# Choosing each expert's tokens in two halves of the sequence, on 32 partitions, with a merge

## The chip, the core and the metric

The kernel runs on one core of one Trainium2 chip. The metric is the device time of one execution in microseconds. Three executions of the kernel before took 2032.78, 2034.25 and 2040.07 us; their median is 2034.25.

## What is computed

One encoder block. 16 learned meta tokens are put ahead of 1024 tokens of width 1024, so the sequence has L = 1040 rows. First come a normalization, a projection, differential attention, a pooling mixer and an output projection. Then comes the part that matters here, a mixture of 16 experts in which every expert chooses its own tokens:

```python
cap = EXPERT_CAPACITY_FACTOR * L // N_EXPERTS          # 2 * 1040 // 16 = 130
aff = softmax(h @ w_router, axis=-1)                   # 1040 tokens x 16 experts
gates, idx = lax.top_k(swapaxes(aff, 1, 2), cap)       # per expert: 130 largest of 1040
xg = h[idx]
a = silu(xg @ w_gate) * (xg @ w_up)
y = (a @ w_down) * gates[..., None]
out = zeros(L, D).at[idx].add(y)                       # the order of the 130 does not matter
```

The meta tokens are dropped at the end. Everything is float32.

## The kernel before

The kernel is written out by hand for five engines, each with its own instruction stream, and semaphores between them. Every engine carries out its stream in the order of the program; a `link` is a semaphore wait of an engine for its own last instruction.

The attention half runs to about 560 us. Then a loop over NT = 9 tiles of P = 128 tokens (the last has 16) multiplies by w_out (L1522), adds the residual (VectorE, L1197), normalizes (L1203), transposes (L1500), multiplies by the router's weights (L1510), and SyncE writes h and its normalized form to the DRAM tensors `sums` and `table`.

Routing follows, at about 665 us, with nothing of the experts' products beside it:

- TensorE transposes the logits of the nine tiles into PSUM, tokens on partitions (L1536). VectorE and ScalarE make the softmax over the 16 experts (L1208 to L1214, L878).
- TensorE transposes the affinities back, so that each expert is a partition (L1541), and VectorE copies the 16 x 1040 out of PSUM as `affT` (L1216).
- VectorE finds the 130 largest in ROUNDS = 17 rounds of eight: MAX8 (L1220) finds eight values, FIND_INDEX8 (L1221) their positions, MATCH_REPLACE8 (L1223) overwrites them with -1. Each is one pass over the 1040 columns, and each is linked. The last round has no replacement, so there are 50 passes.
- The positions are cast to float32 (L1224). Four transposes (L1545) put the first 128 and the last CAPX = 2 entries of positions and gates on partitions, and four VectorE copies (L1228) bring them to `idx` and `gat`, each with an increment of `route_ready`.
- GpSimd and TensorE wait for `route_ready` to reach 4 (L628, L1616). GpSimd gathers the rows of expert 0 from `table` with two indirect DMAs (L605, L607), and those of expert 1 as soon as the buffers are free. TensorE transposes them (L1560, L1561).

While the search runs, ScalarE has already cut the first four weight units into a high part (L887). VectorE cuts their low part (L1235) right behind L1228, in program order.

Then 16 experts follow, in which TensorE multiplies by w_gate, w_up and w_down (L1587, L1590), SyncE streams the weights through four buffers (L427), and GpSimd gathers and scatters. At the end the sums are copied to the output (L495).

The regions of SBUF are shared by hand. `tmp_r` holds the logits, the affinities and the sorted lists in this phase; in the attention it is used by other tiles. `g2`, the gain of the second normalization, is loaded by SyncE at L449 when the attention's last product is done, ahead of the loads for the tiles (L456 to L466).

## Time and profile before

| | us |
|---|---|
| median of three runs | 2034.25 |
| the profiled execution, its own time | 2033.44 |
| its span in the trace | 2031.7 |
| TensorE busy | 1810.5 (89%) |
| VectorE busy | 1552.2 (76%) |
| ScalarE busy | 1313.9 (65%) |
| GpSimd busy | 840.5 (41%) |
| mean granted clock of TensorE | 0.953 |

The busy shares are means over stages with different limits, so the stage that the change touches has to be read by itself: in the 40 slices of the page (50.8 us each) it lies in slices 14 and 15, counted from 1. The groups of instructions give the mean of one instruction and what ended the idle time ahead of it; the timeline gives the order of single instructions; the windows give each engine's busy time and TensorE's granted clock, 1.00 for 2.4 GHz and 0.50 for 1.2 GHz.

### The profile page before, as it was taken

The numbers are of one execution on the slowest core, as the hardware profiler recorded it, in microseconds if no ns is written. First come the engines' busy times: TensorE is split into PE (matmuls) and PEld (weight loads), VectorE is DVE, ScalarE is ACT, GpSimd is POOL, SyncE is SP. The second block draws the span as 40 slices with busy tenths as digits, with TensorE's granted clock in tenths as the row PEclk, the third lists the DMA queues.
The fourth block names the chain that finished last, engine by engine and source line by source line (L and its number), as shares of the span: only waits on it lengthen the run. The fifth ranks groups of instructions, "written<-read, shape, count | busy, mean of one in ns | idle before, by whom it ended". The sixth has DMA issues, their size and how long they took to land.

```text
span 2031.7 us, 37674 instructions
## 1 busy us (share of the span) xinstructions
PE 1810.5 (89%) x15654; PEld 1611.5 (79%) x15654; DVE 1552.2 (76%) x1558; ACT 1313.9 (65%) x1736; POOL 840.5 (41%) x578
## 2 busy tenths in 40 slices
PE   4999869999689119899999999999999999999994
PEld 3798747676545009799999999999999999999994
DVE  5139977888763876688888888888888888888882
ACT  5126666777622206677877877877877877878772
POOL 1045640000021024636556556455466465465351
PEclk9999989999889559899999999999999999999997
DMA  5012284241154226799999999999999999999994
GB/s 191 15 49 78 89 177 128 59 90 54 42 176 168 86 93 219 263 344 326 354 331 352 352 326 351 354 324 348 353 327 349 353 325 351 355 324 353 344 321 125
DMA packets 243177, 488.56 MB, mean 240 GB/s; under 512 B 9296, under 2 KB 28368, under 8 KB 242816
## 3 DMA queue, kind: packets, MB, share of 16 engines
q1 hardware_dynamic: 233920, 456.33, 63.3%
q0 software_dynamic: 9088, 29.83, 6.8%
q8 instruction: 124, 2.03, 0.4%
q14 instruction: 45, 0.37, 0.1%
HBM read 456.31 MB, written 34.01 MB: 241 GB/s over the span
## 4 chain that ended last, share of the span: by engine, by line
PE 72%; DVE 12%; ACT 6%; issue 5%; POOL 3%; DMA 2%; SPq 0%; DVEq 0%; ACTq 0%; POOLq 0%
PE PS L1587 34%; PE PS L1590 16%; PE PS L1522 3%; PE PS L1365 3%; PE PS L1350 3%; PE PS L1441 2%; PE PS L1389 2%; DVE tmp_r L1090 2%; PE PS L1421 2%; ACT w_hi L887 2%; PE PS L1404 2%; PE PS L1575 1%; PE PS L1560 1%; POOL act_f L639 1%; DMA w_out_r<-in_w_out 1%
## 5 line engine op out<-in xcount | busy, mean ns | idle before, releaser
L1235 DVE TENSOR_TENSOR w_lo<-raw,w_hi 128x2048 bf16<-128x2048 f32 x384 | 917.6, 2396 | 193.0 <-ACT w_hi L887 192.9
L887 ACT ACTIVATE w_hi<-raw 128x2048 fp32r<-128x2048 f32 x384 | 731.3, 1909 | 40.2 <-PE PS L1590 36.4
L1587 PE MATMUL PS<-x_hl,w_hi 128*128 128x260 f32 x4096 | 618.6, 293 | 4.9 <-DVE gate_s L1242 2.5
L1587 PEld LDWEIGHTS PS<-x_hl,w_hi 128*128 128x128 f32 x4096 | 523.0, 190 | 5.9 <-DVE w_lo L1235 2.9
L639 POOL TENSOR_TENSOR act_f<-silu,up_s 128x260 f32<-128x260 f32 x128 | 194.6, 1521 | 383.7 <-issue 370.4
L1590 PE MATMUL PS<-x_bf,w_lo 128*128 128x130 bf16 x4096 | 329.4, 222 | 0.0
L1587 PE MATMUL PS<-a_hl,w_hi 128*128 128x260 f32 x2048 | 308.5, 293 | 0.0
L1587 PEld LDWEIGHTS PS<-a_hl,w_hi 128*128 128x128 f32 x2048 | 261.2, 189 | 0.7 <-DVE w_lo L1235 0.2
L1590 PEld LDWEIGHTS PS<-x_bf,w_lo 128*128 128x128 bf16 x4096 | 239.3, 98 | 26.4
L642 POOL TENSOR_TENSOR a_hl<-act_f,a_hl 128x260 fp32r<-128x260 f32 x128 | 177.3, 1386 | 116.0 <-ACT a_hl L910 116.0
L896 ACT ACTIVATE low_sum<-PS 128x260 f32<-128x260 f32 x320 | 122.7, 383 | 132.5 <-PE PS L1590 131.9
L640 POOL TENSOR_TENSOR a_bf<-silu,up_s 128x260 bf16<-128x260 f32 x128 | 185.0, 1445 | 0.0
L1590 PE MATMUL PS<-a_bf,w_lo 128*128 128x130 bf16 x2048 | 164.2, 222 | 0.0
L1590 PEld LDWEIGHTS PS<-a_bf,w_lo 128*128 128x128 bf16 x2048 | 119.1, 98 | 12.0
L625 POOL TENSOR_TENSOR out_r<-out_r,hp_r 128x1024 f32<-128x1024 f32 (+1 forms) x9 | 21.5, 2388 | 212.0 <-DMA hp_r<-sums 211.9
L910 ACT ACTIVATE a_hl<-act_f 128x260 fp32r<-128x260 f32 x128 | 53.0, 414 | 84.7 <-POOL act_f L639 84.7
L1365 PE MATMUL PS<-hT_hi,w_in_hi 128*128 128x346 f32 (+1 forms) x288 | 98.8, 343 | 2.9 <-issue 2.9
L768 ACT ACTIVATE aT_hi<-PS 128x384 fp32r<-128x384 f32 (+1 forms) x108 | 49.5, 458 | 70.5 <-PE PS L1404 69.6
L605 POOL DMA_INDIRECT xg<-table,idx x16 | 45.6, 2848 | 117.2 <-DVE gat L1228 93.4
L1389 PE MATMUL PS<-stk 128*128 128x348 f32 (+1 forms) x432 | 85.8, 348 | 9.2 <-DMA stk<-parts 4.8
L1365 PE MATMUL PS<-hT_lo,w_in_hi 128*128 128x346 f32 (+1 forms) x288 | 93.2, 324 | 0.0
L1365 PE MATMUL PS<-hT_hi,w_in_lo 128*128 128x346 f32 (+1 forms) x288 | 93.0, 323 | 0.0
(160 smaller groups left out, 2508.3 us busy)
## 6 DMA issues: line engine op xcount, KB each, us to landing
raw<-in_w_gate SPq DMA_DIRECT2D x64, 2048.0 KB, 11.6
raw<-in_w_up SPq DMA_DIRECT2D x64, 2048.0 KB, 9.8
raw<-in_w_down SPq DMA_DIRECT2D x64, 2048.0 KB, 8.9
stk<-parts POOLq DMA_DIRECT2D x24, 520.0 KB, 9.5
w_raw<-in_w_in SPq DMA_DIRECT2D x12, 512.0 KB, 4.4
parts<-stage SPq DMA_DIRECT2D x16, 346.0 KB, 3.0
w_out_r<-in_w_out SPq DMA_DIRECT2D x2, 2048.0 KB, 19.8
sums<-out_half SPq DMA_DIRECT2D x16, 256.0 KB, 2.0
```

The costliest lines, as they stand in the source:

```text
L639: pool.tensor_tensor(act_f[u][:], gate[:], up_s[u][:], ALU.mult).then_inc(a_pool, 1)
L640: pool.tensor_tensor(a_bf[e % 2][:, fs, :], gate[:], up_s[u][:], ALU.mult).then_inc(a_pool, 1)
L642: pool.tensor_tensor(a_hl[e % 2][:, fs, CAP:2 * CAP], act_f[u][:], a_hl[e % 2][:, fs, 0:CAP].bitcast(F32), ALU.subtract).then_inc(a_pool, 1)
L887: act.activation(w_hi[n % CUT][:], raw[g % RAW][:, :, 256 * u:256 * u + 256], ACT.Copy).then_inc(hi_ready, 1)
L896: act.activation(low_sum[g % 2][:], PS[:, b:b + 2, CAP:2 * CAP], ACT.Copy).then_inc(part_ready, 1)
L1235: dve.tensor_tensor(w_lo[n % CUT][:], raw[g % RAW][:, :, 256 * u:256 * u + 256], w_hi[n % CUT][:].bitcast(F32), ALU.subtract).then_inc(lo_ ...
L1350: ins = pe.matmul(PS[0:R, t % 4, :], h, w[:, k, :], start=k == 0 and n == 0, stop=k == KD - 1 and n == 2)
L1365: ins = pe.matmul(PS[:, i % 4, 0:WID[c]], w, h, start=k == 0 and n == 0, stop=k == KD - 1 and n == 2)
L1389: ins = pe.matmul(PS[0:R, 3 * m + c, 0:CHW], stk[b][:, m, n, P * q:P * q + R], stk[b][:, m, 2, CHS * c:CHS * c + CHW], start=n == 0, stop= ...
L1522: ins = pe.matmul(PS[0:R, 2 * (t % 2) + half, :], mixT[:, k, P * t:P * t + R], w_out_sb[half][:, k, :], start=k == 0, stop=k == HEADS - 1)
L1587: pe.matmul(PS[:, bank, 0:2 * CAP], hi[:, k, cols], of_hl[:, k, :], start=begins and k == 0, stop=False, skip_group_check=True)
L1590: ins = pe.matmul(PS[:, bank, 0:CAP], lo[:, k, cols], of_bf[:, k, :], start=False, stop=ends and k == KD - 1, skip_group_check=True)
```

## The change

The tokens are split in half A (tiles 0 to 3, 512 tokens) and half B (tiles 4 to 8, 528 tokens). The nine tiles go to ten slots so that slots 2n and 2n+1 hold a tile of A and one of B; slot 8 has no tile and is set to -1. One transpose now turns a pair of slots, 32 rows, so that `affT` has 32 partitions (16 experts in half A, 16 in half B) and 528 columns. The rounds are the same 17 passes on that shape, and give for every expert a list of 136 from A and one from B, each from largest to smallest.

The 130 largest of both are, for i from 0 to 129, the larger of A[i] and B[129 - i]. Eight products with two slices of the identity in place of four transposes bring both lists to partitions, B's shifted by two so that a reversal of 128 partitions and one of 2 align them; VectorE copies them out (`both`), two products with a reversed identity `rev` turn B's part, and five VectorE operations choose. The reversed identity is a new block of the constants, loaded by SyncE behind `g2`. `route_ready` is now told twice instead of four times.

```diff
--- before.py
+++ after.py
@@ -63,6 +63,16 @@
 PADW = 8
 LP = L + 2 * PADW
 ROUNDS = -(-CAP // 8)
+PAIRS = NT - NT // 2
+HALF_A = P * (NT - PAIRS)
+HALF_B = L - HALF_A
+
+
+def half_slot(t):
+
+    return 2 * t if t < NT - PAIRS else 2 * (t - NT + PAIRS) + 1
+
+
 SLOT = 8 * 512
 FT = FF // P
 RAW, CUT = 4, 4
@@ -115,7 +125,8 @@
 C_EDGE = 3 * P
 C_COS = C_EDGE + GROUPS * 16
 C_SIN = C_COS + L
-C_END = C_SIN + L
+C_REV = C_SIN + L
+C_END = C_REV + P
 
 
 def constants():
@@ -123,6 +134,7 @@
     c = np.zeros((P, C_END), np.float32)
     p = np.arange(P)
     c[p, C_ID + p] = 1.0
+    c[p, C_REV + P - 1 - p] = 1.0
     c[:, C_BLK:C_BLK + P] = (p[:, None] // DH == p[None, :] // DH) / DH
     c[:, C_ONE:C_ONE + P] = 1.0 / DV
     t = np.arange(L)
@@ -219,12 +231,16 @@
         hn = [cut(out_r, (4 + i) * D, D) for i in (0, 1)]
         hnT = [cut(out_r, (6 + i) * D, D, a=KD) for i in (0, 1)]
         g2 = out_r[:, 8 * D:9 * D]
-        affT = trig_r[0:E, D:D + L]
+        affT = trig_r[0:2 * E, D:D + HALF_B]
 
         lgT = tmp_r[0:E, 0:NT * P]
-        lg = cut(tmp_r, NT * P, NT * E, a=NT)
-        mv, mif, mi = (tmp_r[0:E, at:at + 8 * ROUNDS] for at in (1500, 1700, 1900))
+        lg = cut(tmp_r, NT * P, 2 * PAIRS * E, a=2 * PAIRS)
+        mv, mif, mi = (tmp_r[0:2 * E, at:at + 8 * ROUNDS] for at in (1500, 1700, 1900))
         mi = mi.bitcast(U32)
+        both = tmp_r[:, 2100:2100 + 8 * E].rearrange("p (r s e) -> p r s e", r=2, s=4)
+        rev = tmp_r[:, 2300:2300 + P]
+        lost = tmp_r[:, 2500:2500 + 2 * E].rearrange("p (r e) -> p r e", r=2)
+        step = tmp_r[:, 2600:2600 + 2 * E].rearrange("p (r e) -> p r e", r=2)
 
         raw = [at(f"raw{i}", i * 4 * SLOT, [KD, 512]) for i in range(RAW)]
         w_hi = [at(f"w_hi{i}", RAW * 4 * SLOT + i * 2 * SLOT, [KD, 256], F32R) for i in range(CUT)]
@@ -276,7 +292,7 @@
         nb = sb("nb", [P, 2, 2])
         zs = sb("zs", [P, 2, 4, 2])
         rl = sb("rl", [P, 2])
-        sm = sb("sm", [P, 3, NT])
+        sm = sb("sm", [P, 3, 2 * PAIRS])
         idx = sb("idx", [P, 2, E], I32)
         gat = sb("gat", [P, 2, E])
 
@@ -319,9 +335,10 @@
             sem(n) for n in ("wo_done", "h2_ready", "ssq2", "var2", "std2", "hn_ready", "hn_tr",
                              "hnT_ready", "rout_done", "lgT_ready"))
         s_sums, s_table = [sem("s_sums0"), sem("s_sums1")], [sem("s_table0"), sem("s_table1")]
-        lg_tr, lg_sub, lg_exp, aff_ready, aff_tr, ids_ready, ids_tr, route_ready = (
+        lg_tr, lg_sub, lg_exp, aff_ready, aff_tr, ids_ready, ids_tr, both_ready, turned, route_ready = (
             sem(n) for n in ("lg_tr", "lg_sub", "lg_exp", "aff_ready", "aff_tr", "ids_ready",
-                             "ids_tr", "route_ready"))
+                             "ids_tr", "both_ready", "turned", "route_ready"))
+        s_rev = sem("s_rev")
         s_w = [sem(f"s_w{i}") for i in range(RAW)]
         s_gath, s_gathx, xg_tr, x_ready, xl_ready = (
             sem(n) for n in ("s_gath", "s_gathx", "xg_tr", "x_ready", "xl_ready"))
@@ -393,7 +410,7 @@
                 sp.dma_start(wr[:], w_router[0].rearrange("(k p) e -> p k e", p=P)).then_inc(s_small, 16)
             sp.wait_ge(wv_lo_pool, 2)
             sp.wait_ge(wv_lo, 2)
-            sp.dma_start(trig_r[:], consts[:, C_COS:C_END]).then_inc(s_trig, 16)
+            sp.dma_start(trig_r[:], consts[:, C_COS:C_REV]).then_inc(s_trig, 16)
 
             def load_w_out(half):
                 sp.dma_start(w_out_sb[half], w_out[0].rearrange("(k p) n -> p k n", p=P)[:, :, 512 * half:512 * half + 512]
@@ -447,6 +464,7 @@
             load_gate_up(0, 3)
             sp.wait_ge(pv_third, 3 * TRIOS)
             sp.dma_start(g2, ln2_g[0, :].partition_broadcast(P)).then_inc(s_g2, 16)
+            sp.dma_start(rev, consts[:, C_REV:C_END]).then_inc(s_rev, 16)
 
             def load_hx(t):
                 b = t % 2
@@ -625,7 +643,7 @@
                 pool.tensor_tensor(hx[b][0:R, :], hx[b][0:R, :], hp_r[b][0:R, :], ALU.add).then_inc(h_ready, 1)
             for s in (*s_table, *s_sums):
                 pool.wait_ge(s, 16 * (NT // 2 + (s in (s_table[0], s_sums[0]))))
-            pool.wait_ge(route_ready, 4)
+            pool.wait_ge(route_ready, 2)
 
             def hidden(e, i):
 
@@ -1205,15 +1223,18 @@
 
 
             dve.wait_ge(lg_tr, 1)
-            lp = PS[:, 7, 0:NT * E].rearrange("p (t e) -> p t e", t=NT)
+            slots = 2 * PAIRS
+            lp = PS[:, 7, 0:slots * E].rearrange("p (t e) -> p t e", t=slots)
             link(dve.tensor_reduce(sm[:, 0, :], lp, AX.X, ALU.max))
-            dve.tensor_tensor(lg, lp, sm[:, 0, :].unsqueeze(2).broadcast_to([P, NT, E]), ALU.subtract).then_inc(lg_sub, 1)
+            dve.tensor_tensor(lg, lp, sm[:, 0, :].unsqueeze(2).broadcast_to([P, slots, E]), ALU.subtract
+                              ).then_inc(lg_sub, 1)
             dve.wait_ge(lg_exp, 1)
             link(dve.tensor_reduce(sm[:, 1, :], lg, AX.X, ALU.add))
             link(dve.reciprocal(sm[:, 2, :], sm[:, 1, :]))
-            dve.tensor_tensor(lg, lg, sm[:, 2, :].unsqueeze(2).broadcast_to([P, NT, E]), ALU.mult).then_inc(aff_ready, 1)
+            link(dve.tensor_tensor(lg, lg, sm[:, 2, :].unsqueeze(2).broadcast_to([P, slots, E]), ALU.mult))
+            dve.memset(lg[:, slots - 2, :], -1.0).then_inc(aff_ready, 1)
             dve.wait_ge(aff_tr, 1)
-            link(dve.tensor_copy(affT, PS[0:E, 0:3, :].rearrange("p b n -> p (b n)")[:, 0:L]))
+            link(dve.tensor_copy(affT, PS[0:2 * E, 0:2, :].rearrange("p b n -> p (b n)")[:, 0:HALF_B]))
 
             for r in range(ROUNDS):
                 best = mv[:, 8 * r:8 * r + 8]
@@ -1223,9 +1244,15 @@
                     link(dve.match_replace(affT, best, affT, -1.0))
             dve.tensor_copy(mif, mi).then_inc(ids_ready, 1)
             dve.wait_ge(ids_tr, 1)
-            for n, (dst, rows) in enumerate(((idx[:, 0, :], P), (gat[:, 0, :], P), (idx[0:CAPX, 1, :], CAPX),
-                                             (gat[0:CAPX, 1, :], CAPX))):
-                dve.tensor_copy(dst, PS[0:rows, 4, n * E:(n + 1) * E]).then_inc(route_ready, 1)
+            dve.tensor_copy(both, PS[:, 4, 0:8 * E].rearrange("p (r s e) -> p r s e", r=2, s=4)).then_inc(both_ready, 1)
+            dve.wait_ge(turned, 1)
+            turn = PS[:, 5, 0:4 * E].rearrange("p (r s e) -> p r s e", r=2, s=2)
+            dve.tensor_tensor(gat[:], both[:, :, 1, :], turn[:, :, 1, :], ALU.max).then_inc(route_ready, 1)
+            dve.tensor_tensor(lost, both[:, :, 1, :], turn[:, :, 1, :], ALU.is_lt)
+            link(dve.scalar_tensor_tensor(out=step, in0=turn[:, :, 0, :], scalar=float(HALF_A), in1=both[:, :, 0, :],
+                                          op0=ALU.add, op1=ALU.subtract))
+            link(dve.tensor_tensor(step, step, lost, ALU.mult))
+            dve.tensor_tensor(idx[:], step, both[:, :, 0, :], ALU.add).then_inc(route_ready, 1)
 
 
             def cut_lo(n):
@@ -1533,17 +1560,28 @@
             pe.wait_ge(lgT_ready, NT)
             pe.wait_ge(pad_set, 1)
             for t in range(NT):
-                ins = pe.transpose(PS[:, 7, t * E:(t + 1) * E], lgT[:, P * t:P * t + P], ident[0:E, 0:E])
+                at = half_slot(t) * E
+                ins = pe.transpose(PS[:, 7, at:at + E], lgT[:, P * t:P * t + P], ident[0:E, 0:E])
             ins.then_inc(lg_tr, 1)
             pe.wait_ge(h2_ready, NT)
             pe.wait_ge(aff_ready, 1)
-            for t in range(NT):
-                ins = pe.transpose(PS[0:E, t // 4, (t % 4) * P:(t % 4) * P + P], lg[:, t, :], ident)
+            for n in range(PAIRS):
+                ins = pe.transpose(PS[0:2 * E, n // 4, (n % 4) * P:(n % 4) * P + P],
+                                   lg[:, 2 * n:2 * n + 2, :].rearrange("p t e -> p (t e)"), ident)
             ins.then_inc(aff_tr, 1)
             pe.wait_ge(ids_ready, 1)
-            for n, (src, at, rows) in enumerate(((mif, 0, P), (mv, 0, P), (mif, P, CAPX), (mv, P, CAPX))):
-                ins = pe.transpose(PS[0:rows, 4, n * E:(n + 1) * E], src[:, at:at + rows], ident[0:E, 0:E])
+            first, second = ident[0:2 * E, 0:E], ident[0:2 * E, E:2 * E]
+            for n, (src, of, main, rest) in enumerate((
+                    (mif, first, 0, P), (mv, first, 0, P), (mif, second, CAPX, 0), (mv, second, CAPX, 0))):
+                pe.matmul(PS[:, 4, n * E:(n + 1) * E], src[:, main:main + P], of, start=True, stop=True)
+                ins = pe.matmul(PS[0:CAPX, 4, (4 + n) * E:(5 + n) * E], src[:, rest:rest + CAPX], of,
+                                start=True, stop=True)
             ins.then_inc(ids_tr, 1)
+            pe.wait_ge(s_rev, 16)
+            pe.wait_ge(both_ready, 1)
+            pe.matmul(PS[:, 5, 0:2 * E], rev, both[:, 0, 2:4, :].rearrange("p s e -> p (s e)"), start=True, stop=True)
+            pe.matmul(PS[0:CAPX, 5, 2 * E:4 * E], rev[0:CAPX, P - CAPX:P],
+                      both[0:CAPX, 1, 2:4, :].rearrange("p s e -> p (s e)"), start=True, stop=True).then_inc(turned, 1)
 
 
             def x_transposes(e, b):
@@ -1613,7 +1651,7 @@
                     if n in (0, 1) and e == E - 1:
                         y_transposes(E - 2, n)
 
-            pe.wait_ge(route_ready, 4)
+            pe.wait_ge(route_ready, 2)
             for b in range(3):
                 x_transposes(0, b)
             for e in range(E + 1):
```

## Rows read from the trace of the kernel before

**Rows 1.** The page: span, and 40 slices of VectorE, GpSimd and TensorE's granted clock.

```profile
span 2031.7 us, 37674 instructions
...
DVE  5139977888763876688888888888888888888882
...
POOL 1045640000021024636556556455466465465351
PEclk9999989999889559899999999999999999999997
```

**Rows 2.** Busy time by engine: start:end, length, PE, PEld, DVE, ACT, POOL, clock, DMA.

```profile
680.00:685.00 5.00, 0.00 (x0) 0.00 (x0) 4.86 (x7) 0.00 (x0) 0.00 (x0) 0.50 0.01 2
920.00:960.00 40.00, 40.00 (x426) 38.11 (x425) 34.38 (x26) 30.81 (x37) 29.34 (x17) 1.00 0.90 320
```

**Rows 3.** VectorE's groups from 555 to 740 us, shapes kept apart: busy, mean ns.

```profile
L1220 DVE MAX8 tmp_r<-trig_r 16x8 f32<-16x1040 f32 x17 | 20.9, 1232 | 0.6
L1221 DVE FIND_INDEX8 tmp_r<-tmp_r,trig_r 16x8 uint32<-16x1040 f32 x17 | 20.8, 1223 | 0.0
L1223 DVE MATCH_REPLACE8 trig_r<-tmp_r,trig_r 16x1040 f32<-16x1040 f32 x16 | 19.4, 1213 | 0.0
...
L1203 DVE SCALAR_TENSOR_TENSOR out_r<-out_r,st 128x1024 f32<-128x1024 f32 x8 | 10.3, 1285 | 0.3
...
L1203 DVE SCALAR_TENSOR_TENSOR out_r<-out_r,st 16x1024 f32<-16x1024 f32 x1 | 1.3, 1273 | 0.0
...
L1216 DVE COPY trig_r<-PS 16x1040 f32<-16x1040 f32 x1 | 1.2, 1228 | 2.3 <-PE PS L1541 2.3
...
L1209 DVE TENSOR_REDUCE sm<-PS 128x9 f32<-128x144 f32 x1 | 0.3, 309 | 3.1 <-PE PS L1536 3.1
...
L1187 DVE MEMSET tmp_r<- 16x112 f32 x1 | 0.2, 152 | 0.0
```

**Rows 4.** Timeline ahead of the search: start us, us, engine, line, operation, count.

```profile
665.06 0.61 PE L1510 MATMUL PS<-out_r,wr 128*16 128x16 f32 x16 [0.37 <-ACT out_r L850]
...
665.93 1.14 PE L1536 MATMUL PS<-cst,tmp_r 16*128 16x16 f32 x9 [0.26 <-ACT tmp_r L856]
...
669.19 2.08 PE L1541 MATMUL PS<-cst,tmp_r 128*16 128x128 f32 x9 [2.12 <-DVE tmp_r L1214]
```

**Rows 5.** Timeline from the end of the search to the first transposes of expert 0.

```profile
738.28 0.45 PE L1545 MATMUL PS<-cst,tmp_r 16*128 16x16 f32 x4 [67.02 <-DVE tmp_r L1224]
738.77 0.17 DVE L1228 CAST idx<-PS 128x16 int32<-128x16 f32 x1 [0.54 <-PE PS L1545]
...
739.10 8.88 DVE L1235 TENSOR_TENSOR w_lo<-raw,w_hi 128x2048 bf16<-128x2048 f32 x4
740.04 8.90 POOL L605 DMA_INDIRECT xg<-table,idx  x1 [93.44 <-DVE gat L1228]
...
755.87 0.45 PE L1560 MATMUL PS<-cst,xg 128*128 128x128 f32 x1 [17.14 <-DMA xgx<-table,idx]
```

**Rows 6.** Timeline: the second gather, and the first expert products after each of two pauses.

```profile
760.99 0.97 POOL L605 DMA_INDIRECT xg<-table,idx  x1 [10.84 <-PE PS L1561]
...
761.92 2.10 PE L1587 MATMUL PS<-x_hl,w_hi 128*128 128x260 f32 x8 [1.22 <-DVE x_hl L1270]
...
827.74 2.10 PE L1587 MATMUL PS<-x_hl,w_hi 128*128 128x260 f32 x8 [1.22 <-DVE x_hl L1270]
```

**Rows 7.** Busy time by engine in the microseconds in which the granted clock rises.

```profile
767.00:768.00 1.00, 1.00 (x11) 1.00 (x10) 0.01 (x1) 0.42 (x2) 0.00 (x0) 0.86 0.00 0
...
832.00:833.00 1.00, 1.00 (x13) 0.96 (x13) 0.00 (x0) 0.04 (x1) 0.00 (x0) 0.93 0.99 385
```

**Rows 8.** Timeline where the added DMA would be issued.

```profile
562.13 0.35 SPq L449 DMA_DIRECT2D out_r<-in_ln_g  x1
...
570.05 4.96 POOL L625 TENSOR_TENSOR out_r<-out_r,hp_r 128x1024 f32<-128x1024 f32 x2 [156.89 <-DMA hp_r<-sums]
...
580.29 1.23 DVE L1197 TENSOR_TENSOR out_r<-PS,out_r 128x1024 f32<-128x1024 f32 x1 [4.26 <-issue]
```

## The prediction

> **What bounds the kernel now.** I read the page's slices first. In slices 14 and 15 VectorE works on (8 and 7 tenths) while GpSimd stands at 0 and 2 and TensorE's granted clock is at 5 tenths, its lower level of 1.2 GHz [rows 1]. The windows say it sharply: from 680 to 685 us VectorE is busy for 4.86 of 5 us, every other engine for 0.00, and the DMA share is 0.01 [rows 2]. So in this stretch one engine is the whole kernel, and nothing prefetched is still on its way. The groups by line name the work: 17 MAX8, 17 FIND_INDEX8 and 16 MATCH_REPLACE8 on 16 partitions x 1040, of 1232, 1223 and 1213 ns [rows 3]; they are 61.1 us together (20.9 + 20.8 + 19.4). The timeline shows who waits behind them: four transposes (L1545), four small copies (L1228), then the first gather of GpSimd (idle 93.44 us before it), then the transposes of expert 0 at 755.87 [rows 5]. After the first two experts TensorE is busy for 40.00 of 40 us at the full 2.4 GHz [rows 2]. It has no slack to give back, so an earlier start of the experts is an earlier end, microsecond for microsecond.
>
> **The change part by part.** The sum is made against the profiled execution's own 2033.4 us (span 2031.7 [rows 1] and 1.7 around it). The median of the runs is 2034.25, 0.8 above.
>
> Searches. The rounds stay 17, since one half may hold all 130 winners; what shrinks is each pass, from 1040 columns to 528 (half A, 512 tokens, is padded). A pass costs a part per column and a fixed part. The reduce of 144 columns took 309 ns [rows 3]; between it and MAX8 lie 896 columns and 923 ns, 1.03 ns a column; between it and the 1024-column multiply-add (1285 ns) 1.11. I take 1.04, close to MAX8's own row, so 512 columns fewer are 0.533 us a pass, and 50 x 0.533 = 26.7 us. Bounds: if the whole 309 ns of that small row were fixed, a column costs (1232 - 309) / 1040 = 0.89 ns and the passes give 22.7; if nothing is fixed, 1.18 ns and 30.3. That there are 32 partitions instead of 16 I cost at nothing: the same multiply-add took 1285 ns on 128 partitions and 1273 on 16 [rows 3]. No row has MAX8 on 32, which is a rival below.
>
> Copy out of PSUM (L1216). It was 1.23 us for 1040 columns [rows 3]; with 528 it loses 0.53.
>
> Transposes of the affinities. Nine took 2.08 us at the lower clock [rows 4], 0.23 each; five remain: 0.92 off. The total taken off the path is 26.7 + 0.5 + 0.9 = 28.1.
>
> Softmax. Ten slots instead of nine are 16 more columns in each of five operations: 5 x 0.017 = 0.1. The memset of the empty slot with -1 is new and stands on the path: 0.15, as the one of 112 columns [rows 3], and a wait: 0.2 in all.
>
> Products in place of transposes after the search. Four transposes took 0.45 [rows 5]. Now there are eight products with a slice of the identity. A product of fp32 is issued twice: the last tile's router shows 16 instructions for its eight, 0.61 us together with narrow weights of 16 columns, 0.038 each [rows 4]. With weights of 128 columns nine transposes took 1.14, 0.127 each [rows 4]. Four of the eight have 128 weight columns and four have two, so 8 x 0.127 + 8 x 0.038 = 1.3, which is 0.9 more than before. Bounds: all 16 at 0.038 give 0.6 (+0.2), all at 0.26 (twice the wide row) 4.2 (+3.7); I am nearer the lower, since both kinds have a row. In Terms of "TensorE: Matmul & The Clock Gate" the Trainium skill says that a transpose in transpose mode is four times as fast as plain handling of FP32. That speaks against this step. The router's rows here show a factor of two in instructions and nothing larger; if each of the eight cost four times a transpose's 0.127, an estimate by that page, they would take 4.1 and the kernel would end 2.8 us later than my sum.
>
> The merge. New on the path are: the copy `both` of 128 columns, 0.28 (128 columns at 1.04 ns and 0.15 fixed); two hand-offs to and from TensorE at 0.04, as from 738.73 to 738.77 [rows 5]; the two products that reverse half B, four instructions, 2 x 0.127 + 2 x 0.038 and some 0.2 until the last has drained, 0.5; and five VectorE operations on 32 columns in place of four on 16. The old four took 0.33 together, from 738.77 to 739.10 [rows 5], as nothing linked them. Of the new five, three are linked: 0.17 + 3 x 0.21 = 0.8, so +0.5. Sum of the merge: 0.28 + 0.08 + 0.5 + 0.5 = 1.4. Bounds 0.8 (nothing drains, links free) and 2.5 (0.3 for each linked operation, double for the products). The two results are told by two increments; the later one, idx, is VectorE's last before L1235, as before, so the gather meets the same neighbour.
>
> Added in all: 0.1 + 0.2 + 0.9 + 1.4 = 2.6 us. Net: 28.1 - 2.6 = **25.5 us off**.
>
> What hides the rest. The load of the reversed identity (64 KB) is queued on SyncE behind g2 at 562.13 and ahead of the loads of hx and hp. It costs one issue, some 0.4 us, before GpSimd's addition at 570.05, whose two results (4.96 us) are there at 575.0; VectorE takes the first only at 580.29 [rows 8]. So 5 us of slack cover it, and if the cover were gone it would cost 0.4. The reverse is there 140 us before its use, and TensorE's added wait for it is free. ScalarE's cutting of the first weights and their DMAs are over by 680 [rows 2], while the new end of the search is near 712: nothing else is late next. L1235, four times, follows the routing at once, and GpSimd's first gather takes 8.90 us beside it against 0.97 for the second [rows 5, 6]. This is untouched.
>
> TensorE's clock. The pause is 25 us shorter, but at its end the clock is still at 1.2 GHz. It rose 5.4 us after the first expert product in one place (761.92 to 767.28) and 4.4 in the other (827.74 to 832.14) [rows 6, 7], where 0.86 and 0.93 are the means of a microsecond that begins at 0.5 and ends at 1. A rise later or earlier by 1 to 2 us costs at most half of that, so +-1 us each.
>
> **The rivals.**
> The clock. The rise is not tied to a number of products: the two above came after unequal amounts of work. With the start moved by 25 us both may land worse, or a third dip may open between the first two experts, where TensorE already waits. Three such microseconds at half speed in each of three places: 2008 + 4.5 = 2012. In "What's actually happening" of "TensorE: Matmul & The Clock Gate" the Trainium skill holds that this point depends on where the first product happens to lie, which would allow it either sign.
> The first experts eat a part. Ahead of 827.74 TensorE pauses once more and its clock falls again [rows 6, 7], so the first two experts are not bound by it alone. If a wait there were set by absolute time (a DMA), the gain would be cut; against this, the loads there are issued by events that all move with the search. Price 8 us: 2016.
> The searches cost by partitions. If MAX8 and its kin serve 32 partitions in twice the time of 16, a pass of 528 costs 1.25 us instead of 1.23. Then the gain of 26.7 turns into a loss of about 1, the added 2.6 stay, the copy and the transposes give 1.4, and the kernel ends at 2033.4 + 1.0 + 2.6 - 1.4 = 2036, slower than before. This decides as soon as a pass gives less than (2.6 - 1.4) / 50 = 24 ns. Against it stand the two multiply-adds on 16 and 128 partitions; for it, only that no search row on more partitions exists.
> The gather slips ahead. If GpSimd's first gather came before L1235 it would take about 1 us instead of 8.9 and the kernel would end near 2000. Against it: GpSimd starts 0.9 us after its release, and VectorE begins L1235 at once.
> The change doing other than it says would show as passes on 1040 columns, or as fewer than 17 rounds; the code leaves no room for either.
>
> **How the numbers follow.** 2033.4 - 25.5 = 2007.9; I forecast 2008 us. Chances: the forecast within its bounds 0.80, clock 0.08, first experts 0.06, partitions 0.03, gather 0.03. The range takes in the bounds: 30.3 for the passes with the cheap ends (0.2 + 0.8 in place of 2.3) gives 2033.4 - 30.4 = 2003; 22.7 with the dear ends of 3.7 and 2.5 gives 2033.4 - (22.7 + 1.4 - 0.3 - 6.2) = 2015.8, for which I take 2015, as not all end dear together. Half a per cent is about what a measurement of this kernel can tell from no change, 10 us: faster by more needs a time under 2024, which holds for all cases but the one of the partitions. Faster 0.95, the same 0.04, slower 0.01 (a loss over 10 us has no mechanism here).
>
> **What the profile after would show.** MAX8, FIND_INDEX8 and MATCH_REPLACE8 on 32 x 528 at 700, 690 and 680 ns; the small copy at 695; 16 TensorE instructions in about 1.3 us where L1545 was; from the last FIND_INDEX8 to the first L1235 about 3.4 us instead of 1.1; that L1235 near 713.6 instead of 739.10; the first gather again near 8.9; the first expert product near 736.4; the last stretch unchanged. I am wrong if the passes stay above 1 us, if the first expert's start moves but the end moves much less, or if the stretch from 762 to 830 takes more than 2 us longer.

## The result, and the profile after

The changed kernel took 2003.13 us (median of four, 1998.77 to 2007.89) beside 2035.45 for the one before (also the median of four). The ratio is 0.9839, 95% interval 0.9808 to 0.9870. Applied to the median of 2034.25 from which I started, that is 2001.5 us, some 33 us faster, where I had forecast 25.5 and a lower end of 2003. The profiled execution took 2001.01, its span fell from 2031.7 to 1999.2. The sign was right, the size was too small by 7 us.

The page of the kernel after, the same lines as before [rows 1]:

```profile
span 1999.2 us, 37703 instructions
...
DVE  5129987888774667888888888888888888888882
...
POOL 1045550000012025537547547546547556556351
PEclk7999989999879668999999999999999999999997
```

TensorE's low clock still lies in slices 14 and 15, but at 6 tenths each in place of 5, and VectorE's share there fell from 8 and 7 tenths to 6 and 6.

The groups of VectorE of the kernel after, beside [rows 3] (busy us, mean ns of one):

```profile
L1241 DVE MAX8 tmp_r<-trig_r 32x8 f32<-32x528 f32 x17 | 11.9, 699 | 0.6
L1242 DVE FIND_INDEX8 tmp_r<-tmp_r,trig_r 32x8 uint32<-32x528 f32 x17 | 11.7, 689 | 0.0
...
L1244 DVE MATCH_REPLACE8 trig_r<-tmp_r,trig_r 32x528 f32<-32x528 f32 x16 | 10.9, 680 | 0.0
...
L1237 DVE COPY trig_r<-PS 32x528 f32<-32x528 f32 x1 | 0.7, 696 | 1.4 <-PE PS L1569 1.4
```

The passes take 699, 689 and 680 ns in place of 1232, 1223 and 1213: 0.53 us less each, and 26.7 us together. 32 partitions cost nothing, which a run below (before_half) separates from the length. The copy out of PSUM fell from 1228 to 696 ns.

The timeline of the kernel after, beside [rows 4] and [rows 5]:

```profile
670.58 1.22 PE L1569 MATMUL PS<-cst,tmp_r 128*32 128x128 f32 x5 [2.34 <-DVE tmp_r L1235]
...
711.33 0.22 DVE L1245 CAST tmp_r<-tmp_r 32x136 f32<-32x136 uint32 x1
...
711.61 0.60 PE L1576 MATMUL PS<-cst,tmp_r 32*128 32x16 f32 x2 [39.80 <-DVE tmp_r L1245]
...
714.16 0.21 PE L1577 MATMUL PS<-cst,tmp_r 32*2 32x16 f32 x2
714.41 0.29 DVE L1247 COPY tmp_r<-PS 128x128 f32<-128x128 f32 x1 [2.86 <-PE PS L1577]
...
714.84 0.60 PE L1582 MATMUL PS<-tmp_r 128*128 128x32 f32 x2 [0.47 <-DVE tmp_r L1247]
...
715.67 0.19 DVE L1250 TENSOR_TENSOR gat<-tmp_r,PS 128x32 f32<-128x32 f32 x1 [0.98 <-PE PS L1583]
...
716.32 0.19 DVE L1255 TENSOR_TENSOR idx<-tmp_r 128x32 int32<-128x32 f32 x1
716.43 8.89 DVE L1262 TENSOR_TENSOR w_lo<-raw,w_hi 128x2048 bf16<-128x2048 f32 x4
717.38 2.29 POOL L623 DMA_INDIRECT xg<-table,idx  x1 [69.61 <-DVE idx L1255]
719.98 1.73 POOL L625 DMA_INDIRECT xgx<-table,idx  x1 [0.30 <-issue]
...
724.88 0.45 PE L1598 MATMUL PS<-cst,xg 128*128 128x128 f32 x1 [9.25 <-DMA xgx<-table,idx]
...
730.94 2.10 PE L1625 MATMUL PS<-x_hl,w_hi 128*128 128x260 f32 x8 [1.22 <-DVE x_hl L1297]
```

Three things stand here. The five transposes of the affinities took 1.22 us. The products by the identity ran from 711.61 to 714.37, 2.8 us, where I had 1.3, and the merge from 714.41 to 716.43. And GpSimd's first gather took 2.29 us in place of 8.90, beside the same four L1235 (L1262 now), so that the transposes of expert 0 began 8.45 us after the first of these and not 16.77.

The windows in which the granted clock rises, beside [rows 7]:

```profile
734.00:735.00 1.00, 1.00 (x9) 0.96 (x8) 0.00 (x0) 0.00 (x0) 0.00 (x0) 0.87 1.06 414
...
799.00:800.00 1.00, 1.00 (x11) 0.95 (x11) 0.00 (x0) 0.00 (x0) 0.00 (x0) 0.94 1.07 403
```

The means of 0.87 and 0.94 put the rises at 734.26 and 799.12, 3.3 us after the first product of each of the two stretches (730.94 and 795.82), against 5.4 and 4.4 before.

From the timelines of both kernels, the whole span in stretches (us):

| stretch | before | after | difference |
|---|---|---|---|
| start to the store of the last tile's table | 664.00 | 665.17 | +1.17 |
| store to the first L1235 (routing) | 75.10 | 51.26 | -23.84 |
| first L1235 to the first transposes of expert 0 (gather) | 16.77 | 8.45 | -8.32 |
| transposes to the first product | 6.05 | 6.06 | 0.0 |
| first product to the restart behind the second pause | 65.82 | 64.88 | -0.94 |
| restart to the transposes of the last y (L1575, main rows) | 1176.84 | 1176.38 | -0.46 |
| to the end | 27.1 | 27.0 | -0.1 |
| sum | 2031.7 | 1999.2 | -32.5 |

In the table the store is the issue of the DMA that writes the last tile to `table` (L480). So there are two gains, routing and gather, and I had forecast one of them. The small gain behind the first product (0.94 and 0.46) is that of one execution: in the second profile of the kernel after, the stretch from the first product to the restart took 65.9 us again.

### The profile page after: what moved, and what is told of

It is laid out like the page before. It is cut to its first block, busy times and chain, and to the rows that moved or that the text cites. A ratio compares the mean times of both kernels' runs of the same rounds, so it can differ in the third digit from the quotient of the medians.

```text
span 1999.2 us, 37703 instructions
## 1 busy us (share of the span) xinstructions
PE 1811.0 (91%) x15666; PEld 1611.8 (81%) x15666; DVE 1526.0 (76%) x1561; ACT 1313.3 (66%) x1736; POOL 835.0 (42%) x578
## 4 chain that ended last, share of the span: by engine, by line
PE 73%; DVE 11%; ACT 6%; issue 5%; POOL 2%; DMA 2%; SPq 0%; DVEq 0%; ACTq 0%; POOLq 0%
PE PS L1625 35%; PE PS L1628 16%; PE PS L1549 3%; PE PS L1392 3%; PE PS L1377 3%; PE PS L1468 2%; PE PS L1416 2%; DVE tmp_r L1108 2%; PE PS L1448 2%; ACT w_hi L905 2%; PE PS L1431 2%; PE PS L1613 1%; PE PS L1598 1%; POOL act_f L657 1%; DMA w_out_r<-in_w_out 1%
## 5 line engine op out<-in xcount | busy, mean ns | idle before, releaser
L1262 DVE TENSOR_TENSOR w_lo<-raw,w_hi 128x2048 bf16<-128x2048 f32 x384 | 917.5, 2396 | 193.1 <-ACT w_hi L905 193.0
L1122 DVE TENSOR_REDUCE mx<-PS 128x1 f32<-128x1044 f32 (+1 forms) x72 | 89.0, 1236 | 2.8 <-PE PS L1416 2.6
```

The lines of the kernel that those rows point to most:

```text
L1122: return count(dve.tensor_reduce(mx[0:R, s % 2, m:m + 1], PS[0:R, 3 * m:3 * m + 3, 0:CHW], AX.XY, ALU.max))
L1262: dve.tensor_tensor(w_lo[n % CUT][:], raw[g % RAW][:, :, 256 * u:256 * u + 256], w_hi[n % CUT][:].bitcast(F32), ALU.subtract).then_inc(lo_ ...
```

## The experiments

All kernels below were profiled once. The columns that carry the verdicts are taken from their timelines, since they leave out the attention, whose length scatters. Each ratio is against executions of before made beside that kernel, taken from all executions and not from the two medians; "one" marks a single execution, which the verdicts do not use. Where an edit changes the number of increments of `route_ready`, the counts that GpSimd and TensorE wait for change with it.

| kernel | store to first L1235 | first gather | store to first product | time, median us (ratio to before) |
|---|---|---|---|---|
| before | 75.10 | 8.90 | 97.9 | 2034.25 |
| before_again | 75.44 | 8.90 | 99.9 | 2032.76 (0.9990) |
| before_twoin | 75.58 | 8.90 | 99.0 | 2034.79 (1.0010) |
| before_link_early | 75.60 | 8.90 | 100.3 | 2041.85, one |
| before_own_wait | 75.75 | 2.29 | 91.1 | 2030.85, one |
| before_tail | 75.14 | 2.30 | 90.6 | 2024.15, one |
| before_wait | 75.58 | 2.42 | 92.6 | 2026.27 (0.9949) |
| before_hold | 78.85 | 1.09 | 90.8 | 2028.22 (0.9962) |
| before_half | 48.81 | 8.90 | 72.3 | 2008.69, one |
| after | 51.26 | 2.29 | 65.8 | 2003.13 (0.9839) |
| after_again | 50.81 | 2.29 | 65.5 | 1999.76 (0.9839) |
| after_third | 51.28 | 2.30 | 66.8 | 2001.58 (0.9830) |
| after_psum | 50.91 | 2.29 | 67.2 | 2003.28 (0.9861) |
| after_hold | 55.03 | 1.09 | 67.0 | 2003.14 (0.9836) |
| after_transposes | 49.74 | 2.30 | 66.2 | 2005.55 (0.9863) |
| after_transposes2 | 49.73 | 2.30 | 64.3 | 2003.29 (0.9830) |
| after_old_tail | 47.65 | 8.90 | 71.6 | 2003.64, one |

The first column still holds a part that the change does not touch: from the store to the first reduce of the softmax it was anything from 2.65 to 3.48 us. Counted from that reduce, the first L1235 came after 72.0 us in before and before_again and after 48.2 us in after, after_again and after_third, 23.8 us less.

From the first L1235 to the first product the six profiles with a gather of 8.90 us have 22.8 to 24.7 us (mean 23.8), the nine with 2.29 to 2.42 have 14.5 to 17.0 (mean 15.5). So the short gather is worth 8.3 us on average, and the two groups do not meet.

**Does it repeat?** Both kernels again, unchanged.

> The kernel before, unchanged, profiled a second time. The first gather of GpSimd took 8.90 us in the first profile of before (to 0.96 us after the last of four L1235) and 2.29 us in the profile of after (to 1.0 us after the first of four). Theory 1, the gain of 8.3 us there belongs to the code: the gather takes 8.9 us again here, and 2.3 again in the repetition of after. Theory 2, it is luck of one execution: it takes another multiple of 2.2 us here (2.3, 4.5, 6.7 or 8.9), and the time of single executions scatters by about as much. Time 2034 us by both, ratio to before 1.000 with +-0.003.

> The changed kernel, unchanged, profiled a second time. By theory 1 the first gather takes 2.3 us again and the time is 2003 us (ratio 0.984). By theory 2 the gather may take any of 2.3, 4.5, 6.7 or 8.9 us; over several executions the mean gain is nearer the 25 us of my sum than the 32 of the first comparison, so 2003 to 2009 us. The search and the merge (from the store of the last tile's table to the first L1235) take 51.3 us by both.

The times came out at 0.9990 (0.9971 to 1.0008) for before against itself, and 0.9839 (0.9805 to 0.9872) for after. In the timeline of before_again:

```profile
744.44 0.15 DVE L1228 COPY gat<-PS 2x16 f32<-2x16 f32 x1
744.52 8.87 DVE L1235 TENSOR_TENSOR w_lo<-raw,w_hi 128x2048 bf16<-128x2048 f32 x4
745.46 8.90 POOL L605 DMA_INDIRECT xg<-table,idx  x1 [93.78 <-DVE gat L1228]
```

8.90 us again, to the hundredth, and 2.29 again in after_again. It isn't luck of one execution (theory 2 falls); it belongs to the code. The scatter of single executions, 1998 to 2008 and 2029 to 2042 us, has another source: the store of the last tile's table lies anywhere from 660.4 to 669.6 in these profiles, whatever the kernel, and most of that arises between the attention's first product of scores (L1389 of before, at 279 to 281) and its last (532 to 539).

**Is the neighbour on VectorE the cause?** The hold, in both kernels:

```diff
             gather(0)
+            pool.memset(lamj[:, 0:1], 0.0).then_inc(written, 1)
             gather(1)
...
+            dve.wait_ge(written, 1)
             for n in range(CUT):
                 cut_lo(n)
```

> The kernel before, in which GpSimd sets one column behind its first two gather instructions and VectorE waits for that ahead of the first L1235, so that no L1235 runs beside the first gather. If the neighbour on VectorE is what makes the gather long, it takes 1.0 us here; L1235 starts about 3.4 us later, its end and not the gather's landing then sets the first product, which comes 15.5 us after the copies of idx and gat in place of 22.8: 2034 - 7 = 2027 us. Rival, the first gather is long because it is the first (something that GpSimd or the queue has to fetch): it stays at 8.9 us, the held L1235 come on top, and the time is 2034 + 3 to + 9 us.

> The changed kernel with the same hold. By the neighbour theory the first gather takes 1.0 us in every execution, the first product comes 15.2 us after L1255 against 14.5 in the first profile of after, so the profile's time is about 2002 us; and as both kernels are then free of the long gather, before_hold minus after_hold is the change's own gain, 23.8 us (51.3 us of search and merge against 75.1) plus or minus 1.5 for the clock. If the gain of 8.3 us was not the gather's, that difference is 32 us again.

The timeline of before_hold, from the gather to the first product of expert 0:

```profile
744.23 1.09 POOL L606 DMA_INDIRECT xg<-table,idx  x1 [93.80 <-DVE gat L1230]
745.63 0.91 POOL L608 DMA_INDIRECT xgx<-table,idx  x1 [0.30 <-issue]
746.52 0.14 POOL L647 MEMSET lamj<- 128x1 f32 x1
746.69 8.90 DVE L1237 TENSOR_TENSOR w_lo<-raw,w_hi 128x2048 bf16<-128x2048 f32 x4 [3.32 <-POOL lamj L647]
...
749.22 0.45 PE L1563 MATMUL PS<-cst,xg 128*128 128x128 f32 x1 [6.29 <-DMA xgx<-table,idx]
...
756.12 0.47 PE L1563 MATMUL PS<-cst,xg 128*128 128x128 f32 x1 [3.26 <-DVE x_hl L1272]
...
758.60 2.10 PE L1590 MATMUL PS<-x_hl,w_hi 128*128 128x260 f32 x8 [1.22 <-DVE x_hl L1272]
```

1.09 us for the first gather in both kernels. Its length is L1235's doing, and that it is the first gather has nothing to do with it. The time of before_hold fell to 2028.22, ratio 0.9962 (0.9944 to 0.9980), with 2027 expected; after_hold stayed at 2003.14, ratio 0.9836 (0.9804 to 0.9868), with 2002 expected. With both kernels free of the long gather, 24 us are left between their first products (90.8 and 67.0), and 1.26% or 25.6 us between their times, which is uncertain by some 7 us. This is the gain that I had summed. The hold itself gives a part back: L1235 ends later, and the last transposes wait 3.26 us for VectorE's x_hl behind it. So the first product came 15.4 us after the start of the last copy or of L1255, where 15.5 and 15.2 were expected; this is no sooner than in the kernels with the short gather. From there to the restart behind the second pause both kernels took 65.4 us, within the 64.8 to 65.9 of the others.

**What lets GpSimd in?** By this I mean that the gather ends behind the first L1235 and not behind the fourth. I first took the operation right ahead of L1235 for the cause.

```diff
                 dve.tensor_copy(dst, PS[0:rows, 4, n * E:(n + 1) * E]).then_inc(route_ready, 1)
+            dve.tensor_tensor(lamj[:, 0:32], ident[:, 0:32], blk_mean[:, 0:32], ALU.add).then_inc(route_ready, 1)
...
             dve.tensor_tensor(idx[:], step, both[:, :, 0, :], ALU.add).then_inc(route_ready, 1)
+            dve.tensor_copy(lamj[:, 0:16], PS[:, 4, 0:E]).then_inc(route_ready, 1)
```

> The kernel before, with one more VectorE operation of 128 x 32 that reads two tiles of SBUF, behind the last copy of L1228 and ahead of the first L1235; GpSimd and TensorE wait for it too. Both profiles of before have the gather at 8.90 us and both of after at 2.29, and its neighbour, four L1235, is the same. Theory P, what decides is the operation ahead of the first L1235: in before a copy out of PSUM, in after an addition with both inputs in SBUF. Then the gather takes 2.3 us here and the kernel about 2034 - 8 = 2026 us. Rival Q, it is something else that differs (32 partitions, the shape of idx, the products of TensorE): the gather stays at 8.9 and the time at 2034.

> The changed kernel, with one more VectorE copy of 128 x 16 out of PSUM behind L1255 and ahead of the first L1235, and waited for like it. By theory P the gather takes 8.9 us as in the kernel before and the time is 2001 + 8 = 2009 us. By rival Q it stays at 2.3 and 2001 us.

Theory P fell on both sides: 8.90 and 2.29 us, ratios 1.0010 (0.9997 to 1.0023) and 0.9861 (0.9829 to 0.9894). Its rival Q said only that something else differs. The next four runs cut the kernels in two and looked for the place.

```diff
 before_own_wait
+            link(dve.tensor_copy(lamj[:, 0:16], PS[:, 4, 0:E]))
+            dve.tensor_copy(lamj[:, 16:32], PS[:, 4, 0:E]).then_inc(route_ready, 1)
 before_tail
+            link(dve.scalar_tensor_tensor(out=lamj[:, 0:16], in0=PS[:, 4, 0:E], scalar=1.0, in1=blk_mean[:, 0:16],
+                                          op0=ALU.add, op1=ALU.subtract))
+            link(dve.tensor_tensor(lamj[:, 0:16], lamj[:, 0:16], ident[:, 0:16], ALU.mult))
+            dve.tensor_tensor(lamj[:, 0:16], lamj[:, 0:16], blk_mean[:, 0:16], ALU.add).then_inc(route_ready, 1)
 after_old_tail: the search of after, then L1545 and L1228 of before, on rows 0 to 15
 before_half
-                link(dve.max(best, affT))
+                link(dve.max(best, affT[:, 0:528]))
... (the other two passes likewise)
```

> The kernel before, with two more copies of 128 x 16 out of PSUM behind L1228, the second waiting for the first (VectorE waits for itself there, as three of the five operations of the new merge do); GpSimd and TensorE wait for the last. Theory W, a wait of VectorE for itself shortly ahead of the first L1235 is what lets GpSimd in: the gather takes 2.3 us and the first expert product comes 8 us sooner behind the routing. Otherwise it stays at 8.9. Time 2034 or 2026 us, but the trace of the gather decides.

> The kernel before, with three more operations behind L1228 that are of the kinds of the merge's last three: one with an input in PSUM and one in SBUF, then two with both in SBUF, each waiting for the one ahead. Theory M, something in the merge's operations decides: the gather takes 2.3 us. Rival S, what decides lies ahead of the merge (the search on 32 partitions or its length, the products): it stays at 8.9 us.

> The changed kernel with the search on 32 x 528, but behind it the four transposes and four copies of the kernel before, on half A's rows alone; the merge is left out, so each expert takes the 130 of the first half of the sequence. Theory M: the gather takes 8.9 us. Rival S: it stays at 2.3. By the sum the first L1235 comes 3.7 us sooner behind the search than in after (products 0.45 in place of 2.8 us, no merge).

> The kernel before, with the 50 passes on the first 528 columns of the 16 partitions; the second half of the sequence is left out of the choice. It has after's length of the search but before's 16 partitions and tail. The passes take 699, 689 and 680 ns if partitions cost nothing, as my step had it, and 26.7 us less in all. For the gather: if the length of the search (GpSimd's idle time of 70 us in place of 93) decides, it takes 2.3 us; if the number of partitions or the tail does, 8.9.

The last two leave a part of the choice out and so compute something else; their traces serve for the gather and the passes alone. Of the new merge it is two operations that wait for the one ahead, not three as the first expectation says (L1252 and L1254 are linked). The single times of before_own_wait and before_tail, 2030.85 and 2024.15 beside 2029.21 for before, show neither a gain of 8 us nor its absence: the attention alone scatters by more.

The timeline of before_own_wait: the copy that is waited for, the one behind it, the first three L1235 (L1237 here) and the gather:

```profile
744.81 0.15 DVE L1229 COPY lamj<-PS 128x16 f32<-128x16 f32 x1
745.00 0.17 DVE L1230 COPY lamj<-PS 128x16 f32<-128x16 f32 x1
745.09 6.68 DVE L1237 TENSOR_TENSOR w_lo<-raw,w_hi 128x2048 bf16<-128x2048 f32 x3
746.03 2.29 POOL L605 DMA_INDIRECT xg<-table,idx  x1 [94.11 <-DVE lamj L1230]
```

2.29 us in the kernel before. And the timeline of after_old_tail, the search of the kernel after with the tail of the old one:

```profile
709.73 0.15 DVE L1249 COPY gat<-PS 2x16 f32<-2x16 f32 x1
709.81 8.88 DVE L1256 TENSOR_TENSOR w_lo<-raw,w_hi 128x2048 bf16<-128x2048 f32 x4
710.75 8.90 POOL L623 DMA_INDIRECT xg<-table,idx  x1 [66.00 <-DVE gat L1249]
```

8.90 us in the kernel after. So the shape and the length of the search have nothing to do with it (theory S falls, and before_half, with a short search on 16 partitions, has 8.90 too), and of the merge it is no particular operation: two plain copies with a wait of VectorE for itself between them are enough. That the wait does it without the copies is the next step. By the groups of VectorE, before_half also settles the partitions:

```profile
L1220 DVE MAX8 tmp_r<-trig_r 16x8 f32<-16x528 f32 x17 | 11.9, 699 | 0.6
L1221 DVE FIND_INDEX8 tmp_r<-tmp_r,trig_r 16x8 uint32<-16x528 f32 x17 | 11.7, 690 | 0.0
L1223 DVE MATCH_REPLACE8 trig_r<-tmp_r,trig_r 16x528 f32<-16x528 f32 x16 | 10.9, 680 | 0.0
```

16 x 528 takes what 32 x 528 takes in after (699, 689, 680). The first L1235 of after_old_tail came 3.6 us sooner behind the store than in after (47.65 and 51.26), with 3.7 expected, and 4.0 us sooner behind the softmax's first reduce (44.2 and 48.2): this is what the products and the merge cost against the old tail.

**The wait alone, and how near it must stand.**

```diff
 before_wait
                 dve.tensor_copy(dst, PS[0:rows, 4, n * E:(n + 1) * E]).then_inc(route_ready, 1)
+            dve.wait_ge(route_ready, 4)
 before_link_early
-                dve.tensor_copy(dst, PS[0:rows, 4, n * E:(n + 1) * E]).then_inc(route_ready, 1)
+                ins = dve.tensor_copy(dst, PS[0:rows, 4, n * E:(n + 1) * E])
+                if n < 1:
+                    link(ins)
+                else:
+                    ins.then_inc(route_ready, 1)
```

> The kernel before with one line more: VectorE waits for its own four copies (route_ready at 4) ahead of the first L1235, and nothing else changes. By theory W the gather takes 2.3 us and the time falls by about 8 us, 2034 to 2026 (ratio 0.996), without any of the change; then the change's own part of its gain is what is left to 2002, some 24 us. If the wait alone isn't it (in before_own_wait two copies came with it), the gather stays at 8.9 us and the ratio at 1.000.

> The kernel before, with VectorE's wait for itself behind the first of the four copies, so that three copies and four L1235 follow without a wait. If any wait within the last few operations lets GpSimd in, the gather takes 2.3 us. If it must come right ahead of L1235 or within one operation of it, the gather takes 8.9 us.

Timeline of before_wait, the last copy, the first three L1235 (L1236 here) and the gathers:

```profile
741.63 0.15 DVE L1228 COPY gat<-PS 2x16 f32<-2x16 f32 x1
741.82 6.69 DVE L1236 TENSOR_TENSOR w_lo<-raw,w_hi 128x2048 bf16<-128x2048 f32 x3
742.64 2.42 POOL L605 DMA_INDIRECT xg<-table,idx  x1 [93.82 <-DVE gat L1228]
745.37 1.73 POOL L607 DMA_INDIRECT xgx<-table,idx  x1 [0.30 <-issue]
```

One wait, which costs VectorE 0.1 us, and the kernel before took 2026.27 us: ratio 0.9949, 0.9931 to 0.9968, with 0.996 expected. The same place in before_link_early, where the wait stands behind the first copy (744.68, a gap of 0.04 us follows) and three copies follow it:

```profile
744.68 0.17 DVE L1228 CAST idx<-PS 128x16 int32<-128x16 f32 x1 [0.54 <-PE PS L1549]
744.89 0.17 DVE L1228 COPY gat<-PS 128x16 f32<-128x16 f32 x1
...
745.07 0.15 DVE L1228 COPY gat<-PS 2x16 f32<-2x16 f32 x1
745.15 8.88 DVE L1239 TENSOR_TENSOR w_lo<-raw,w_hi 128x2048 bf16<-128x2048 f32 x4
746.08 8.90 POOL L605 DMA_INDIRECT xg<-table,idx  x1 [93.93 <-DVE gat L1228]
```

8.90 us. With no operation between the wait and L1235 (before_wait), or with one (before_own_wait, before_tail, and after itself, where L1255 stands between), the gather gets in at the end of the first L1235; after_psum has two and gets in as well; with three it does not. Where between two and three the limit lies, and whether operations or time count, these runs don't separate. All the waits tried are for VectorE's own results; whether a wait for another engine at that place does the same was not tested.

**The term that was too small.** Transposes in place of the eight products:

```diff
-                pe.matmul(PS[:, 4, n * E:(n + 1) * E], src[:, main:main + P], of, start=True, stop=True)
-                ins = pe.matmul(PS[0:CAPX, 4, (4 + n) * E:(5 + n) * E], src[:, rest:rest + CAPX], of,
-                                start=True, stop=True)
+                pe.transpose(PS[:, 4, c:c + 2 * E], src[:, main:main + P], ident[0:2 * E, 0:2 * E])
+                ins = pe.transpose(PS[0:CAPX, 4, 12 * E + c:14 * E + c], src[:, rest:rest + CAPX],
+                                   ident[0:2 * E, 0:2 * E])
```

> The changed kernel, in which the eight products by slices of the identity are eight transposes of all 32 partitions; the copy takes the halves it needs. The sixteen instructions took 2.8 us in the profile of after where I had 1.3. Theory, a product of fp32 costs about four times a transpose: the eight transposes take about 0.8 us, the stretch from L1245 to L1247 shrinks by 2.0 us, and the gather stays at 2.3 us, since the operation ahead of L1235 is the same: 1999 us. Rival, the 2.8 us come from the wide weights of 32 partitions at 1.2 GHz and not from the kind of instruction: the transposes take over 2 us too.

> The changed kernel, unchanged, for the comparison of times on this chip: ratio 0.984, gather 2.3 us, and 51 us from the last table store to the first L1235.

> after_transposes once more, beside the changed kernel on the same chip. Its first profile has 1.5 us less to the first L1235, but its four times (2005 to 2006) lay above those of after. If the transposes are worth what the trace says, its median is 1 to 2 us below that of after_third here. If something of them costs time elsewhere, it is above it again by some 4 us, and the segments of the two profiles say where.

The timeline of after_transposes, the first and the last of the eight and the copy behind them:

```profile
715.95 0.31 PE L1575 MATMUL PS<-cst,tmp_r 32*128 32x32 f32 x1 [39.83 <-DVE tmp_r L1245]
...
716.55 0.24 PE L1576 MATMUL PS<-cst,tmp_r 32*2 32x32 f32 x1
716.83 0.29 DVE L1247 COPY tmp_r<-PS 128x128 f32<-128x128 f32 x1 [0.94 <-PE PS L1576]
```

From 715.95 to the copy at 716.83 it is 0.9 us, against 2.8 (711.61 to 714.41) for the products. The way from the store to the first L1235 is 49.74 and 49.73 us against 51.26, 50.81 and 51.28, 1.4 us less on average; from the softmax's first reduce it is 46.3 us in both against 48.2 in all three, 1.9 less, with 2.0 expected. The timed executions can't show that: beside after_third at 0.9830 (0.9807 to 0.9852) the second run gave 0.9830 (0.9805 to 0.9854). The four times of its first run, all at 2005 to 2006 where 1999 was expected, did not come again (1997.7 to 2007.8). By the trace this is the shortest up to L1235 of the kernels that choose from the whole sequence, by the times it is level with after.

## Why the prediction was right or wrong, point by point

What bounds the kernel: right. VectorE's search was the whole kernel in its stretch, and what it lost came off the end; the stretch of the experts took 1176.4 us in place of 1176.8.

Searches: right to 0.1 us, 26.7 forecast and measured, with 0.53 us a pass. 32 partitions at nothing: right, 16 x 528 and 32 x 528 take the same. The rival of the partitions is out.

The copy (0.53) and the transposes (0.92 forecast, 0.86 measured): right. Softmax and memset: 0.3 forecast; the way from the first reduce to the first transpose took 2.31 us in place of 2.08, 0.2.

Products in place of transposes: mis-sized. They took 2.8 us from the first to the copy behind, against 1.3 forecast and 0.5 before. I priced a product's two instructions at a transpose each, 0.127 with wide weights. The timeline after shows two wide instructions to each 0.53 us (711.61 to 712.14), 0.26 apiece: double my row, and what I had as the upper bound of a price. A narrow product took 0.14 (712.14 to 712.28), 0.07 for each of its two instructions where I had 0.038. The page "TensorE: Matmul & The Clock Gate" of the Trainium skill (Terms), from which I had estimated 4.1 us, was nearer for the wide ones: 0.53 us is four times 0.127.

The merge: 1.4 forecast over the old copies, 1.7 measured (2.02 us from 714.41 to 716.43, less 0.33). The reversing pair with its hand-off took 0.83 where I had 0.58. I counted three waits among the five operations; the code has two, and from the first of the five to L1235 it was 0.76 us (715.67 to 716.43) where I had 0.8. The two terms together, 4.0 us in place of 2.3, leave a net gain of the routing of 23.8 us where I had 25.5. The first L1235 came at 716.43 and not at 713.6: 1.7 of the 2.8 us are these terms, 1.2 the attention of that execution.

**The step that failed** is that the later increment, idx, being VectorE's last before L1235, "so the gather meets the same neighbour", and that its 8.90 us beside L1235 are therefore "untouched". The neighbour is the same and the meeting is not. In the kernel before, four copies without a wait run straight into four L1235, and the first gather ends on GpSimd 0.96 us after the end of the last L1235 (739.10 + 8.88 = 747.98, end at 748.94). In the kernel after, VectorE waits for itself one operation ahead of L1235, and the gather ends 1.0 us after the end of the first L1235. That gave 6.6 us on GpSimd and 8.3 us to the first transposes in the first pair of profiles, 6.3 to 8.3 us to the first product in the three kernels that add little but the wait (92.6, 91.1 and 90.6, against 98.9 as the mean of before's two), and 10 us (6 to 14) in the timed before_wait. My rival "the gather slips ahead", at 3 in 100, had the right place and nearly the right size (2000 us), but not the mechanism: the gather did not come before L1235 at about 1 us, it ended behind the first L1235 at 2.29. And the argument against it, that VectorE begins L1235 at once, looked at the order and not at the gap. The row that should have made me ask was the pair 8.90 and 0.97 [rows 5, 6]: I used it to say that nothing changes, when it showed a wait of 7.9 us which hung on something I could not name.

What the page "SBUF — State Buffer" of the Trainium skill says bears on this. Under "Who interferes with whom" it has that an operation of VectorE with both inputs in SBUF contends with a GpSimd instruction that reads SBUF (the gather's list idx lies there), and under "SBUF: two separate sides" that of such a pair the one that starts first keeps the shared ports for its whole instruction. By that rule the gather gets in at the end of the first L1235, and the trace of after agrees (2.29 us); in the kernel before it waited through four instructions (8.90 us), and there the measurement decides. No run here shows the ports themselves.

TensorE's clock: right within its bound of 1 us each, and what it gave is not the change's. In the first pair the two rises came sooner by 2.0 and 1.1 us, and the stretches behind them gained 0.9 and 0.5. In after_again the first rise came 5.6 us after the first product (726.21; the mean clock of 731 to 732 is 0.59), and the stretch took the 65.9 us of before; in all seventeen profiles it took 64.8 to 65.9, in kernels of both kinds. The rivals of the clock and of the first experts did not happen. The cover over the added DMA held: GpSimd's additions ran from 571.46 to 576.42, and VectorE took the first at 581.45 after 4.0 us of idle time (4.3 before).

The two misses have opposite signs: -1.7 us for products and merge, +8.3 for the gather. The range of 2003 to 2015 held the median by 0.1 us and not the ratio's 2001.5. That the median still touches its edge is luck: one miss took off a part of the other.

What stays open is why a wait of VectorE shortly ahead opens the way at the end of the first L1235. The traces give one more sign: in all kernels with the long gather the four L1235 take 2268 to 2274 ns each, and in all the others 2280 to 2293. L1235 itself takes a little longer where the gather is not kept waiting to its end; why was not tested.

## What to carry to other kernels

Where GpSimd has an indirect DMA to issue while VectorE has a row of long operations on two SBUF tiles queued, look at how long the DMA instruction itself takes: if it ends just after the last of them, a wait of VectorE for its own last result, right ahead of the row, is worth trying; in this kernel it cost 0.1 us and gave 6 to 14 in timed executions, 6 to 8 in the traces. Passes over long rows on few partitions get cheaper by putting a part of the columns on idle partitions: half the columns on twice the partitions saved 0.53 of 1.23 us in each of 50 passes, while the products and the merge of two sorted lists by one reversed comparison cost 4.0 us more than the old tail (2.1 with transposes in place of the products). And when a profile has a figure for the same instruction that is ten times another, its condition belongs in the list of rivals with more than a few per cent, whatever the change is about.

## What the runs showed of the hardware that was not expected

The first indirect DMA of GpSimd took 8.90 us in six of the seventeen profiles, 2.29 to 2.42 in nine and 1.09 in two. In the six, three or more VectorE operations ran without a wait ahead of L1235; in the nine there was a wait with at most two behind it; in the two, L1235 was held back. A wide product of fp32 at 1.2 GHz, with 128 columns of weights and 16 moving ones, took 0.53 us for its two instructions, where a transpose with as many weight columns and moving ones took 0.13. And the attention, which none of these kernels changes, scatters by 9 us from one execution to the next.
